# Second dense half used for both token halves in one go, and the waiting data of expert 4 parked outside the ring of expert weights

**Profile.** The page is one execution under the profiler, slowest core; times in us unless marked ns, Lnnn a source line. Parts: engine busy times, 40 slices in busy tenths (PEclk is TensorE's granted clock), DMA queues, the critical chain, the costliest instruction groups (busy, mean ns, idle before and its releaser), DMA issues.

```text
span 646.6 us, 13400 instructions
## 1 busy us (share of the span) xinstructions
PE 511.8 (79%) x5836; PEld 374.6 (58%) x5836; DVE 232.1 (36%) x487; ACT 184.5 (29%) x409; POOL 25.6 (4%) x50
## 2 busy tenths in 40 slices
PE   8999999999999988878647655965584496558685
PEld 7889998899888755555423433533352254325453
DVE  5499886853654632222211211121121112112113
ACT  6498566453443132121211111111111111111113
POOL 0410302000000000000000000000000000000000
PEclk9999999999999999979977988988798888879889
DMA  9976764558399999999999999999999999999992
GB/s 324 385 270 260 262 232 158 179 222 362 132 379 345 407 425 456 424 415 432 438 435 438 435 435 438 435 429 410 438 435 438 438 435 435 438 435 423 412 420 110
DMA packets 16862, 239.55 MB, mean 370 GB/s; under 512 B 1985, under 2 KB 2113, under 8 KB 5442
## 3 DMA queue, kind: packets, MB, share of 16 engines
q1 hardware_dynamic: 16546, 238.58, 88.6%
q10 hardware_dynamic: 288, 0.56, 0.2%
HBM read 238.09 MB, written 1.05 MB: 370 GB/s over the span
## 4 chain that ended last, share of the span: by engine, by line
DMA 47%; PE 46%; DVE 2%; ACT 2%; issue 1%; SPq 0%; POOLq 0%; POOL 0%; DVEq 0%; ACTq 0%
DMA ring<-in_w_expert 44%; PE psum L718 14%; PE psum L1086 10%; PE psum L701 6%; PE psum L1119 5%; DMA landing<-in_dense 3%; PE psum L895 1%; PE psum L918 1%; PE psum L756 1%; PE psum L777 1%; DVE lows L1708 1%; PE psum L686 1%; PE psum L1110 1%; PE psum L1002 1%; PE psum L1046 1%
## 5 line engine op out<-in xcount | busy, mean ns | idle before, releaser
L1086 PE MATMUL psum<-ring,xg 128*32 128x256 f32 x2048 | 149.7, 453 | 80.9 <-DMA ring<-in_w_expert 73.3
L1086 PEld LDWEIGHTS psum<-ring,xg 128*32 128x32 f32 x2048 | 73.1, 129 | 148.1 <-DMA ring<-in_w_expert 77.6
L1513 ACT ACTIVATE small<-psum 128x128 f32<-128x128 f32 x32 | 8.9, 278 | 268.5 <-PE psum L1086 268.5
L718 PE MATMUL psum<-split_w,split_act 128*128 128x512 f32 x264 | 84.9, 395 | 0.0
L2148 DVE SCALAR_TENSOR_TENSOR small<-small,psum 128x128 f32<-128x128 f32 x32 | 9.2, 288 | 204.0 <-ACT small L1513 204.0
L1708 DVE TENSOR_TENSOR lows<-landing,split_w 128x2048 fp32r<-128x2048 f32 x27 | 61.6, 2289 | 31.4 <-ACT split_w L1280 31.3
L1280 ACT ACTIVATE split_w<-landing 128x2048 fp32r<-128x2048 f32 (+2 forms) x35 | 57.9, 1669 | 39.2 <-PE psum L718 13.6
L2159 DVE COPY ybuf<-psum 32x128 f32<-32x128 f32 x120 | 34.9, 291 | 69.1 <-PE psum L1119 68.3
L701 PE MATMUL psum<-split_act,split_w 128*128 128x256 f32 x320 | 57.7, 283 | 0.0
L718 PEld LDWEIGHTS psum<-split_w,split_act 128*128 128x128 f32 x264 | 49.6, 188 | 10.5 <-issue 0.4
L718 PE MATMUL psum<-lows,split_act 128*128 128x512 f32 x132 | 51.4, 390 | 0.0
(11 more groups left out here) (230 smaller groups left out, 529.2 us busy)
## 6 DMA issues: line engine op xcount, KB each, us to landing
ring<-in_w_expert SPq DMA_DIRECT2D x24, 6144.0 KB, 47.7
ring<-in_w_expert SPq DMA_DIRECT2D x31, 1024.0 KB, 7.7
landing<-in_dense SPq DMA_DIRECT2D x27, 1024.0 KB, 4.9
ring<-in_w_expert SPq DMA_DIRECT2D x7, 2048.0 KB, 40.0
landing<-in_dense SPq DMA_DIRECT2D x5, 512.0 KB, 8.2
work<-in_turned SPq DMA_DIRECT2D x3, 512.0 KB, 5.9
res<-in_x SPq DMA_DIRECT2D x2, 512.0 KB, 12.6
work<-in_mem SPq DMA_DIRECT2D x1, 1024.0 KB, 8.3
```

What stands on the lines that cost most here:

```text
L718: i = mm(b, tokens_of(src[t], k0 + k, h), w[a][:, k, :], start=first and k == 0 and n == 0, stop=last and k == CT - 1 and n == 2)
L1086: i = mm(half[SLOTS * strip:SLOTS * strip + SLOTS], xg[:, CT * part + k, SLOTS * j:SLOTS * j + SLOTS], w[:, k, :, P * strip:P * strip + P] ...
L1513: nc.scalar.activation(th, half[:, 0:P], ACT.Tanh, scale=0.5).then_inc(gu_tanh, 1)
```

**Starting point.**

- time, median of 3: 647.3 us (647.12 to 647.3)
- the profiled execution: its time, its span: 648.41 us, 646.6 us
- granted TensorE clock, mean: 0.936
- TensorE matmul busy: 511.8 us (79%)
- VectorE, ScalarE busy: 232.1 us (36%), 184.5 us (29%)
- DMA: 239.55 MB, mean 370 GB/s
- chain that ended last: DMA 47%, TensorE 46%; loads of expert weights 44%
- 6 MB expert loads, issue to landing: 47.7 us median of 24

**Computes.**

```python
def memory_cross_attention(hn, mem, norm_mem, w_xq, w_xkv, w_xo):
    ...
    o = jnp.einsum('bhsm,bmhd->bshd', p, v).reshape(B, S, D_MODEL)
    return o @ w_xo

def hier_moe(xn, w_router_group, b_router_group, w_router_expert, b_router_expert, w_gate_up, w_down):
    ...
    g_logits = (xt @ w_router_group + b_router_group).astype(jnp.float32)
    ...
    e_logits = (xt @ w_router_expert + b_router_expert).astype(jnp.float32).reshape(N, N_GROUPS, EXPERTS_PER_GROUP)
    ...
    def expert_block(args):
        e, xb = args
        gate, up = jnp.split(xb @ w_gate_up[e], 2, axis=-1)
        return (jax.nn.silu(gate) * up) @ w_down[e]

    h = h + hybrid_mixer(rms_norm(h, norm_mix[l]), ...)
    h = h + memory_cross_attention(rms_norm(h, norm_cross[l]), mem, norm_mem[l], w_xq[l], w_xkv[l], w_xo[l])
    h = h + hier_moe(rms_norm(h, norm_ffn[l]), ...)
```

**Change tried.** Three things are done at once. `ahead` becomes three pieces of 512 columns in the tiles of the gathered rows (`xg`) and of the experts' outputs (`ybuf`), so the second side of unit 8 is free and its load is issued before dense half 28 instead of behind the last dense work; the tokens for the router are written to those tiles after the copies to PSUM. Dense half 28 is used for both token halves in one go, ahead of half 29. The four products of half 29's low part with token half 1 move from behind the router's products to the place behind the turned tokens `Tf2`. The load of unit 5's first side, which waits for `xo2`, is issued after those that wait for half 28.

```diff
--- before.py
+++ after.py
@@ -400,7 +400,7 @@
         half_used = sem("half_used")
         last_lo_used = sem("last_lo_used")
         ahead_loaded, moved_first, moved_second = sem("ahead_loaded"), sem("moved_first"), sem("moved_second")
-        ahead_in_ring, in_psum_dve, in_psum_act = sem("ahead_in_ring"), sem("in_psum_dve"), sem("in_psum_act")
+        ahead_staged, in_psum_dve, in_psum_act = sem("ahead_staged"), sem("in_psum_dve"), sem("in_psum_act")
         gain_turned, gain_spread = sem("gain_turned"), sem("gain_spread")
         x_loaded = [sem(f"x_loaded{h}") for h in range(NH)]
         mem_loaded, early_loaded = sem("mem_loaded"), sem("early_loaded")
@@ -448,7 +448,8 @@
 
 
         gain_final = after_routing
-        ahead = unit(8)[:, HALF:HALF + AHEAD]
+        xg_flat = xg.rearrange("p c t -> p (c t)")
+        ahead = [xg_flat[:, 512:], ybuf[:, 0:512], xg_flat[:, 0:512]]
         fin = unit(EXPERT_UNITS[0][1])[:, 0:2048].rearrange("p (h n) -> p h n", h=NH)
 
         final_squares = unit(EXPERT_UNITS[0][1])[:, 2048:3072]
@@ -560,6 +561,7 @@
                 if m == UNIT_3_AT:
                     load_unit(3, (1,))
                 if m == HALVES - 2:
+                    load_unit(8, (1,))
                     await_fill(sp, "xs3")
                     load_unit(10, (1,))
                 if m == HALVES - 1:
@@ -570,7 +572,9 @@
                     await_fill(sp, "out7")
                     load_unit(7)
                     load_unit(8, (0,))
-                    sp.dma_start(ahead, w_expert[BATCH][:, UNIT:UNIT + AHEAD]).then_inc(ahead_in_ring, 16)
+                    for b, home in enumerate(ahead):
+                        at = UNIT + 512 * b
+                        sp.dma_start(home, w_expert[BATCH][:, at:at + 512]).then_inc(ahead_staged, 16)
                 load_half(m)
 
 
@@ -584,11 +588,11 @@
             await_half_used(sp, HALVES - 3)
             load_unit(1, (1,))
             load_unit(2, (0,))
-            await_fill(sp, "xo2")
-            load_unit(5, (0,))
             await_half_used(sp, HALVES - 2)
             load_unit(0, (0,))
             load_unit(2, (1,))
+            await_fill(sp, "xo2")
+            load_unit(5, (0,))
             down3 = w_expert[3][:, 2 * UNIT:]
             sp.dma_start(unit(5)[:, HALF:HALF + D], down3[:, HALF:HALF + D]).then_inc(whole_loaded[3], 16)
             sp.wait_ge(last_lo_used, 1)
@@ -596,9 +600,6 @@
             await_half_used(sp, HALVES - 1)
             load_unit(3, (0,))
             sp.dma_start(unit(5)[:, HALF + D:], down3[:, HALF + D:]).then_inc(whole_loaded[3], 16)
-            sp.wait_ge(in_psum_dve, 2)
-            sp.wait_ge(in_psum_act, 1)
-            load_unit(8, (1,))
             for h in range(NH):
                 await_read(sp, f"route{h}")
             for n, home in enumerate((ybuf, after_routing)):
@@ -952,13 +953,17 @@
 
             tokens_whole(26, ["xo0", "xo1"], os_, "xpv")
             tokens(28, ["xo2", "xo3"], os_, 0, last=False, halves=(0,))
+            tokens(28, ["xo2", "xo3"], os_, 0, last=False, halves=(1,))
             tokens(29, ["xo2", "xo3"], os_, CT, first=False, halves=(0,))
             for c in (0, 1):
                 await_read(pe, f"xo{c}")
             turn("Tf", res, (0, 1))
-            tokens(28, ["xo2", "xo3"], os_, 0, last=False, halves=(1,))
             await_read(pe, "xo2")
             turn_late("Tf2", 0, range(CT, KC))
+            w = slot(HALVES - 1, CT)
+            for k in range(CT):
+                i = mm(pb("xo3"), tokens_of(os_[0], CT + k, 1), w[1][:, k, :], start=False, stop=False)
+            i.then_inc(last_lo_used, 1)
             pe.wait_ge(router_loaded, 16)
             for c in (0, 1):
                 await_read(pe, f"Tf{c}")
@@ -966,11 +971,6 @@
             await_read(pe, "Tf2")
             route(0, 1)
             route(1, 0)
-            await_split(pe, HALVES - 1)
-            w = slot(HALVES - 1, CT)
-            for k in range(CT):
-                i = mm(pb("xo3"), tokens_of(os_[0], CT + k, 1), w[1][:, k, :], start=False, stop=False)
-            i.then_inc(last_lo_used, 1)
             for k in range(CT):
                 for t in (1, 0):
                     i = mm(pb("xo3"), tokens_of(os_[t], CT + k, 1), w[0][:, k, :], start=False,
@@ -1485,16 +1485,18 @@
                                      accum_out=stat[:, LATE_SS + n:LATE_SS + n + 1]).then_inc(late_sumsq, 1)
                 act.wait_ge(late_sumsq, (1, 3, 2, 4)[n])
 
-            act.wait_ge(ahead_in_ring, 16)
+            act.wait_ge(ahead_staged, 48)
             for b in (2,):
                 act.wait_ge(freed[b], READS_IN_A[b])
-                copy(bank(b), ahead[:, 512 * b:512 * b + 512]).then_inc(in_psum_act, 1)
+                copy(bank(b), ahead[b]).then_inc(in_psum_act, 1)
             late_squares(0, 0)
+            act.wait_ge(in_psum_act, 1)
             turned_tokens(0)
             late_squares(1, 0)
             late_squares(0, 1)
             late_squares(1, 1)
             await_fill(act, "Tf3")
+            act.wait_ge(in_psum_dve, 2)
             for n in range(2):
                 i = copy(xT[1][:, n, P:], pb("Tf3")[:, P * n:P * n + P], param("norm_ffn", CT + n))
             release(i, "Tf3")
@@ -1999,10 +2001,11 @@
                 await_read(dve, f"route{h}")
 
             V.memset(rankm_more[:, :, EXPERTS:], -1.0)
-            dve.wait_ge(ahead_in_ring, 16)
+            dve.wait_ge(ahead_staged, 48)
             for b in (0, 1):
                 dve.wait_ge(freed[b], READS_IN_A[b])
-                V.tensor_copy(bank(b), ahead[:, 512 * b:512 * b + 512]).then_inc(in_psum_dve, 1)
+                V.tensor_copy(bank(b), ahead[b]).then_inc(in_psum_dve, 1)
+            dve.wait_ge(in_psum_dve, 2)
             add_xo("xo0", 0, 0)
             add_xo("xo1", 0, 1)
             add_xo("xo2", 1, 0)
```

**Effect.** Run time stayed within half a per cent, down by 0.22%.

The changed kernel took 645.74 us in the median (12 runs, 644.51 to 646.47), the kernel before 647.21 us (12 runs). The ratio is 0.9978 with a 95% interval of 0.9970 to 0.9985: faster by 1.4 us, between 1.0 and 1.9 us. The predicted 645.7 us lay on it.

A forecast was written before the change was run, and what follows sets the result against it. The prediction took the expert-weight DMA stream as the bound: bytes fetched before it is full, and its staying full. Gains of 3.8 less 2.0 (hole) and 0.2 (router's path) gave 1.6 us, so 645.7 us, range 644.5 to 647.1.

The forecast's parts named there:

- The stream sets the end, not TensorE: From about 180 us on, the expert weights' DMA stream sets the time; 433 GB/s between 290 and 600 us.
- The two gains: Ahead of the first expert: early load, 2.4 us, and filled dip, up to 1.4 us; roughly 3.8 us off the queue.
- The early 1 MB: Unit 8's second side moves from about 216 to about 162 us, into an empty stretch: 2.4 us less stream.
- the dip at 205 to 210 us: Half 28 free about 3 us earlier, so two loads come sooner and may fill it: up to 1.4 us.
- The hole that gives back 2 us: Near 225 us the queue runs dry before the first expert's products release loads; gives back about 2 us.
- 4 us of queued work: Backlog in the kernel before at the release at 224.83 us: a load issued at 219.07 landed at 229.8.
- the 1.5 us that pass before new bytes flow: At the restart near 225 us: about 1.5 us until new bytes flow after the queue runs dry.
- The slip of 0.2 us on the router's path: Low products delay the first logits by about 1 us, but VectorE has slack: 0.2 us taken as cost.
- The smaller early transfers: Possible way to no gain: three smaller early transfers delay a dense half TensorE waits for; 647.2 us, no separate chance.

The follow-up runs named there:

- the reordering alone: The changed kernel, but with unit 8's second side loaded in its old place behind the last dense work; 646.77 us, ratio 0.9986.
- the early 1 MB alone: The kernel before with only the data placement changed and unit 8's second side loaded at about 162 us, products and load order as before; 646.63 us, ratio 0.9988.

**Why the prediction came out as it did.**

**The main cause.** From about 180 us on this kernel is one long stream of expert weights at 433 GB/s, and the end moves by what that stream gains or loses. The change puts 1 MB into a stretch where the DMA engines were mostly idle (108 GB/s became 211 GB/s between 160 and 170 us) and fills a dip at 205 to 210 us (313 became 388 GB/s); some of that is lost again in a hole of 2 us that it opens near 224 us, where the queue is empty until the first expert's products free the next buffers. The balance, counted in bytes up to 20 us behind the first expert's start, is 0.60 to 0.63 MB, 1.4 to 1.5 us at 433 GB/s; the timed runs show 1.4 us (1.0 to 1.9).

**The stream sets the end, not TensorE: shown, but for the last stretch (see what stays open).** The prediction took the end from the stream's bytes. The release of the first loads behind the hole was delayed by 1.7 us in the changed kernel: the stream stood still between 226 and 228 us (2 GB/s), TensorE stayed fully busy there and waited for no weights up to 300 us, and the time rose by 1.5 us over the change. Moving 1 MB from ahead of the hole to behind it, with the same products, cost 2.5 us, against the 2.4 us that 1 MB takes at 433 GB/s. The Trainium skill ("DMA: Bandwidth & Descriptors", section "Where 436 GB/s comes from") puts the limit of the 16 ports at 435 GB/s; the 433 GB/s between 290 and 600 us agree, and by that limit next to nothing is left to win in the stream's rate.

**The two gains: 2.4 us held, 1.4 us was somewhat large.** The early 1 MB is worth 2.4 us of stream; with it alone the kernel had fetched 1.03 MB more when the first expert started. For the dip at 205 to 210 us the prediction said up to 1.4 us and put all of it into the sum; the rate in it rose by 75 GB/s over 5 us, 0.38 MB or 0.9 us, and with the reordering alone the kernel became faster by 0.9 us (0.1 to 1.7), with 0.34 to 0.47 MB more fetched, 0.8 to 1.1 us.

**The hole that gives back 2 us: shown, but its forecast size was luck.** In the changed kernel the windows at 222 to 224 and 224 to 226 us show 332 and 94 GB/s; against 433 that is 0.88 MB, 2.0 us, as forecast. The kernel before had 430 and 401 GB/s there. The 2 us of the prediction don't follow from its own terms, though: 4 us of queued work less the 1.5 us that pass before new bytes flow leave 2.5 us to spare, and with 3.8 us taken off that is a hole of 1.3 us. With it the forecast gain would have been 3.8 - 1.3 - 0.2 = 2.3 us, above the measured interval of 1.0 to 1.9 us. That saving bytes ahead of it no longer helps was shown by leaving half a MB of them out: 1.2 us less of stream, and the ratio to the kernel before stayed at 0.9978, as with the change. The load that ends the hole is issued at 224.14 us; by the code it can't come earlier, since it overwrites weights that the first expert's first products have just read.

**How much work the queue still held: mis-sized.** The prediction read about 4 us of backlog in the kernel before from one landing (issued at 219.07, landed at 229.8 us), so 2.5 us to spare. The runs show 0.7 to 1.4 us to spare. With the early 1 MB alone, 1.03 MB (2.4 us) more was fetched when the first expert started, and 0.49 MB (1.1 us) less in the 20 us behind it, so 1.2 us were spared; the gain was 0.8 us (0.1 to 1.4). With the whole change the two are 1.40 MB (3.2 us) and 0.80 MB (1.8 us), so 1.4 us. And in the kernel before, a release that came 1.7 us later, which the backlog should have swallowed but for 0.4 us, left 0.44 MB (1.0 us) less in the same 20 us and cost 1.2 us (0.6 to 1.7), with the DMA rate falling to 295 GB/s at 226 to 228 us. A landing is a poor sign of how long the queue lasts: in the changed kernel the last load ahead of the hole landed at 225.7 us, when the rate had already fallen to 332 GB/s at 222 to 224 us and to 94 GB/s behind that. So two misses stand behind the right total: less was taken off the queue than forecast (3.2 instead of 3.8 us), and less was to spare in it; the hole came out larger than the terms say, and as large as the number written down. With the measured terms the sum is 2.4 + (0.8 to 1.1) - 2.0 = 1.2 to 1.5 us.

**The slip of 0.2 us on the router's path: there is none.** The four products of half 29's low part now come ahead of the router's products, and VectorE gets the first logits 0.9 us later, counted from the first expert's start. It has idle time behind them: its wait for TensorE ahead of the next step shrinks from 1.40 to 0.51 us. The second logits come within 0.01 us of the old distance to the first expert. The rows of the kernel before and of the changed kernel (VectorE's timeline: the logits of token half 0, the next step, the logits of token half 1); 0.69 us of each difference is the earlier start of the whole stage in the second trace:

```profile
210.84 0.26 DVE L1997 SCALAR_TENSOR_TENSOR small<-psum,stat,after_routing 128x40 f32<-128x40 f32 x1 [0.99 <-PE psum L948]
...
214.56 0.69 DVE L1976 TENSOR_TENSOR res<-psum,res 128x512 f32<-128x512 f32 x1 [1.40 <-PE psum L976]
...
217.98 0.26 DVE L1997 SCALAR_TENSOR_TENSOR small<-psum,stat,after_routing 128x40 f32<-128x40 f32 x1 [0.49 <-PE psum L948]
```

```profile
211.05 0.26 DVE L1999 SCALAR_TENSOR_TENSOR small<-psum,stat,after_routing 128x40 f32<-128x40 f32 x1 [1.12 <-PE psum L949]
...
213.88 0.69 DVE L1978 TENSOR_TENSOR res<-psum,res 128x512 f32<-128x512 f32 x1 [0.51 <-PE psum L976]
...
217.30 0.26 DVE L1999 SCALAR_TENSOR_TENSOR small<-psum,stat,after_routing 128x40 f32<-128x40 f32 x1 [0.49 <-PE psum L949]
```

That the first expert itself isn't later shows against a point ahead of the stage, the issue of the last dense load on SyncE's queue (before, then changed): from there to the first expert's first matmul at 223.70 and 223.01 us it is 42.11 and 42.15 us.

```profile
181.59 0.33 SPq L524 DMA_DIRECT2D landing<-in_dense  x1
```

```profile
180.86 0.33 SPq L525 DMA_DIRECT2D landing<-in_dense  x1
```

**The smaller early transfers did no harm.** Three pieces of 256 KB land 11.0 us after their issue where one of 768 KB took 12.0 us, and the wait for a dense half behind them on the chain is 12.45 against 12.37 us.

**What stays open.** The times don't settle whether the two parts of the change add up (0.8 us for the early 1 MB alone and 0.9 us for the reordering alone, 1.4 us together, intervals of 0.6 us and more to either side). The bytes of single executions say that they overlap: in the 20 us behind the first expert's start the kernel before fetched 8.46 MB, the reordering alone 8.43, the early 1 MB alone 7.97 and both together 7.66, so the hole gives back part of what the reordering fetched ahead of it. But a byte count is good to 0.3 MB only. Nor is it settled where between 0.7 and 1.4 us the spare work of the kernel before lies. And the stream doesn't set the last stretch: in the trace of the kernel before, the chain that ended last leaves the loads at 632.6 us, in that of the changed kernel at 602.1 us, and goes mostly over TensorE from there, for 14 and 42 us. No run varied that stretch.

**What to carry to other kernels.**

When a stream of loads sets the end, count bytes by a fixed point behind the change, and find the next event that frees a buffer: work taken off the queue ahead of it is only a gain as long as the queue doesn't run dry before that event, and the excess comes back as a hole of the same size. The next step to try is then to bring that event forward, and not to save more bytes ahead of it; no run here did so, but 1.7 us of delay of it cost 1.5 us. Read how long a queue will last from the fall of the rate in fine windows of a run in which it does run dry, since a landing time made the backlog look larger than it was here (2.5 us to spare by the landing, 0.7 to 1.4 us by the bytes).

**What the runs showed of the hardware.**

In the changed kernel with the release of the next loads delayed, the queue was empty when two loads were issued at 227.81 us. The first bytes move 0.9 us later, the next windows show only 135 GB/s between 228 and 230 us, and the full rate is there from 230 us. At 433 GB/s those 0.27 MB take 0.6 us, so by this estimate about 1.6 us of the stream are lost between issue and flow, in which the queue must hold other work. An unhindered load of 1024 KB (in the kernel before, at 177.1 us) took 4.8 us to land, 2.4 us more than its bytes need. The Trainium skill ("DMA: Bandwidth & Descriptors", section "Latency and other measured facts") speaks of a fixed cost of about 2 us for a DMA; the 2.4 us are of that size. What I had not expected is how softly a queue ends: in the kernel before, with the same delay of the release, the rate went 438, 371, 295 GB/s over 6 us, with no stretch of 2 us that is empty.
